# A fused transformer block on one core: compression weights loaded one by one, six residual blocks on GpSimd, and other PSUM banks for value, branch and output chunks

**Trace summary.** One profiled execution on the slowest core, in us unless ns is written; L12 is line 12 of the kernel. 1 busy time (PEld: TensorE's weight loads), 2 busy tenths in 40 slices (PEclk: granted clock), 3 DMA queues, 4 the chain that ended last, 5 costly groups with the idle time before them and its releaser, 6 DMA issues.

```text
span 1746.9 us, 23954 instructions
## 1 busy us (share of the span) xinstructions
PE 1716.4 (98%) x8155; PEld 1400.9 (80%) x8155; DVE 950.1 (54%) x1338; ACT 839.5 (48%) x1269; POOL 55.2 (3%) x103
## 2 busy tenths in 40 slices
PE   7999999999999999999999989999999999999997
PEld 6888877877777888788888768888888888888886
DVE  5544465755555554455765575555444455554455
ACT  5444456655655554434444464444433344444442
POOL 1000010000000002000000000000000000000000
PEclk9999999999999999999999999999999999999999
DMA  7666665655566768657766556665555666655654
GB/s 235 200 189 182 193 187 133 178 163 162 172 170 174 221 199 264 215 176 246 272 228 232 189 171 180 184 188 182 193 194 193 191 189 184 191 183 189 192 191 137
DMA packets 168278, 336.77 MB, mean 193 GB/s; under 512 B 11408, under 2 KB 13664, under 8 KB 167680
## 3 DMA queue, kind: packets, MB, share of 16 engines
q1 hardware_dynamic: 162512, 317.17, 59.0%
q0 software_dynamic: 5552, 18.44, 4.3%
q10 hardware_dynamic: 128, 0.03, 0.0%
HBM read 327.11 MB, written 8.49 MB: 192 GB/s over the span
## 4 chain that ended last, share of the span: by engine, by line
PE 93%; DVE 3%; ACT 2%; DMA 1%; issue 1%; SPq 0%; DVEq 0%; ACTq 0%
PE ps L516 20%; PE ps L518 20%; PE ps L517 20%; PE ps L665 9%; PE ps L666 8%; PE ps L667 8%; PE ps L562 1%; DMA raw<-in_w_in_dram 1%; PE ps L745 1%; PE ps L723 1%; DVE w_lo L1367 1%; PE ps L708 1%; PE ps L705 1%; ACT w_hi L975 1%; ACT logits L1128 1%
## 5 line engine op out<-in xcount | busy, mean ns | idle before, releaser
L1367 DVE TENSOR_TENSOR w_lo<-raw,w_hi 128x1024 fp32r<-128x1024 f32 x576 | 702.7, 1225 | 672.2 <-ACT w_hi L975 654.3
L975 ACT ACTIVATE w_hi<-raw 128x1024 fp32r<-128x1024 f32 x576 | 605.6, 1057 | 627.9 <-PE ps L518 537.6
L516 PE MATMUL ps<-w_hi,h_hi 128*128 128x512 f32 x896 | 353.2, 394 | 3.3 <-DVE h_lo L1439 1.6
L518 PE MATMUL ps<-w_hi,h_lo 128*128 128x512 f32 x896 | 349.9, 391 | 0.0
L517 PE MATMUL ps<-w_lo,h_hi 128*128 128x512 f32 x896 | 349.6, 390 | 0.0
L665 PE MATMUL ps<-w_hi,h_hi 128*128 128x512 f32 (+1 forms) x704 | 279.5, 397 | 2.6 <-DVE w_lo L1367 2.5
L666 PE MATMUL ps<-w_lo,h_hi 128*128 128x512 f32 (+1 forms) x704 | 273.1, 388 | 0.0
L667 PE MATMUL ps<-w_hi,h_lo 128*128 128x512 f32 (+1 forms) x704 | 272.8, 388 | 0.0
L516 PEld LDWEIGHTS ps<-w_hi,h_hi 128*128 128x128 f32 x896 | 168.7, 188 | 40.8 <-DVE h_lo L1439 2.0
L518 PEld LDWEIGHTS ps<-w_hi,h_lo 128*128 128x128 f32 x896 | 168.7, 188 | 35.6
L517 PEld LDWEIGHTS ps<-w_lo,h_hi 128*128 128x128 f32 x896 | 168.9, 188 | 34.2
(11 more groups left out here) (276 smaller groups left out, 1167.3 us busy)
## 6 DMA issues: line engine op xcount, KB each, us to landing
raw<-in_w_in_dram SPq DMA_DIRECT2D x240, 512.0 KB, 3.6
raw<-in_w_up_dram SPq DMA_DIRECT2D x128, 512.0 KB, 3.8
raw<-in_w_down_dram SPq DMA_DIRECT2D x128, 512.0 KB, 3.8
raw<-in_w_out_dram SPq DMA_DIRECT2D x32, 512.0 KB, 4.5
bias<-bias_table POOLq DMA_DIRECT2D x72, 128.0 KB, 3.7
raw<-in_w_branch_b_dram SPq DMA_DIRECT2D x16, 512.0 KB, 5.8
raw<-in_w_branch_c_dram SPq DMA_DIRECT2D x16, 512.0 KB, 5.2
gate_dram<-stage SPq DMA_DIRECT2D x12, 512.0 KB, 6.1
```

What stands on the lines that cost most here:

```text
L516: pe.matmul(acc, hi[:, kc + k, tok], w_hi[:, slot, k, 0:cols], start=a, stop=False)
L518: mm = pe.matmul(acc, lo[:, kc + k, tok], w_hi[:, slot, k, 0:cols], start=False, stop=b)
L975: act.activation(w_hi[:, slot, :, :], raw[:, slot, :, :], ACT.Copy).then_inc(sem("hi_ready"), 1)
L1367: dve.tensor_tensor(w_lo[:, slot, :, :], raw[:, slot, :, :], w_hi[:, slot, :, :].bitcast(F32), ALU.subtract).then_inc(sem("lo_ready"), 1)
```

**Starting point.**

| what | value |
|---|---|
| median of 3 runs | 1747.69 us (1746.37 to 1749.54) |
| profiled execution, its own time | 1748.23 us |
| its span | 1746.9 us |
| TensorE busy | 1716.4 us, 98% |
| VectorE busy | 950.1 us, 54% |
| ScalarE busy | 839.5 us, 48% |
| GpSimd busy | 55.2 us, 3% |
| DMA | mean 193 GB/s |

**Reference program.**

```python
D_MODEL = 2048; SEQ = 256; BATCH = 1; DEPTH = 1; D_FF = 8192
h = rms_norm(x, norm_mix_pre[l])
proj = h @ w_in[l]
a_qkv, b_q, b_kv, b_gate, c_q, c_k, c_v, m_gate = jnp.split(proj, IN_OFFSETS, axis=-1)
o_a = dilated_attention(...)                  # 3 groups of 8 heads, window/dilation
# compressed, selected and window branch; compress() is gelu(blocks @ w1) @ w2, w1: (2048, 256)
o_b = nsa_attention(...)
o_c = diff_attention(...)                     # difference of two softmax maps
g = jax.nn.sigmoid(m_gate.reshape(bsz, seq, N_BRANCHES, D_MODEL))
mixed = (g[:, :, 0] * (o_a @ w_branch_a[l]) + g[:, :, 1] * (o_b @ w_branch_b[l])
         + g[:, :, 2] * (o_c @ w_branch_c[l]))
x = x + rms_norm(mixed @ w_out[l], norm_mix_post[l])
h = rms_norm(x, norm_mlp_pre[l])
u = jnp.square(jax.nn.relu(h @ w_up[l]))
x = x + rms_norm(u @ w_down[l], norm_mlp_post[l])
```

**Modification.** The compression weights' eight loads of 512 KB are spread: six are issued one by one, after slots 125 to 135, and two after slots 138 and 140, once the last attention output is done. The three value chunks become slots -24 to -1 and take their PSUM banks in turn from three banks, as the later chunks do. A set of copies that was made in two slots is spread over five. The three branch products use bank pairs 1, 0, 2 in place of 0, 1, 2, and the first of them no longer waits for ScalarE's last gate. The first three output chunks use bank pairs 0, 1, 2 in place of 0 each time, in unrolled code, and the first up chunk uses bank pair 3. At the middle boundary six of the eight residual blocks are made on GpSimd, each by a multiplication and an addition in place of one fused instruction on VectorE, and GpSimd also makes the `w_lo` of the fourth up unit. VectorE's order there is changed, and its chain for the reciprocal root has three steps after the root in place of five.

```diff
-STAGE_T = {12: 6, 21: 7, 30: 8, 34: 9, 42: 10, 49: 11, 57: 12, 66: 13}
+STAGE_T = {1 - 3 * CH: 5, 12: 6, 21: 7, 30: 8, 35: 9, 42: 10, 49: 11, 57: 12, 66: 13}
 STAGE_CHUNK = {6: 0, 7: 1, 10: 4, 11: 5, 12: 6, 13: 7}
+SLOTS = range(-3 * CH, NSLOT)
+BR_PAIR = [1, 0, 2]
 BLOCKS_AT = [92, 93, 97, 98, 102, 103, 107, 108]
...
-MID_ORDER = [(0, 0), (0, 1), (1, 0), (1, 1), (0, 2), (1, 2), (0, 3), (1, 3)]
-MID_READY = {tb: n + 1 for n, tb in enumerate(MID_ORDER)}
+MID_ORDER = [(0, 0), (0, 1), (0, 2), (1, 0), (1, 1), (1, 2), (0, 3), (1, 3)]
+MID_READY = {(0, 0): ("mid_first", 1), (1, 0): ("mid_first", 2), (0, 1): ("mid_rest", 1), (0, 2): ("mid_rest", 2),
+             (1, 1): ("mid_rest", 3), (1, 2): ("mid_rest", 4), (0, 3): ("mid_rest", 5), (1, 3): ("mid_rest", 6)}
...
+        def load_w1(v, i, slot):
+
+            dst, src = ((w1k, cmp_k_w1), (w1v, cmp_v_w1))[v]
+            pool.wait_ge(sem("unit_used"), XS + slot)
+            pool.dma_start(dst[:, 4 * i:4 * i + 4, :], src.rearrange("l (c p) n -> p (l c) n", p=P)[
+                :, 4 * i:4 * i + 4, :]).then_inc(sem("w1_loaded"), 16)
+
+        pool.wait_ge(sem("scores_ready"), 2 * NPAIR)
+        for v, i, slot in ((0, 2, 125), (1, 1, 127), (0, 0, 129), (0, 1, 131), (0, 3, 133), (1, 0, 135)):
+            load_w1(v, i, slot)
         pool.wait_ge(sem("pv_done"), NPAIR)
-        for dst, src in ((w1k, cmp_k_w1), (w1v, cmp_v_w1)):
-            for i in range(4):
-                pool.dma_start(dst[:, 4 * i:4 * i + 4, :], src.rearrange("l (c p) n -> p (l c) n", p=P)[
-                    :, 4 * i:4 * i + 4, :]).then_inc(sem("w1_loaded"), 16)
+        for v, i, slot in ((1, 2, 138), (1, 3, 140)):
+            load_w1(v, i, slot)
...
+
+        def mid_part(t, b):
+
+            cols = slice(W * b, W * b + W)
+            pool.tensor_scalar(y[:, t, cols], y[:, t, cols], rstd[:, 1, t:t + 1], None, ALU.mult).then_inc(
+                sem("mid_scaled"), 1)
+            name, value = MID_READY[t, b]
+            pool.wait_ge(sem("mid_scaled"), value)
+            pool.tensor_tensor(mid[:, t, cols], y[:, t, cols], mid[:, t, cols], ALU.add).then_inc(sem(name), 1)
+
+        pool.wait_ge(sem("x_again"), 32)
+        pool.wait_ge(sem("evac_v"), V0["up0"] - 2)
+        pool.wait_ge(sem("rstd_steps1"), 6)
+        mid_part(0, 1)
+        mid_part(0, 2)
+        u = U0["up0"] + 3
+        pool.wait_ge(sem("hi_ready"), u + 1)
+        pool.wait_ge(sem("lo_ready"), u)
+        pool.tensor_tensor(w_lo[:, 3, :, :], raw[:, 3, :, :], w_hi[:, 3, :, :].bitcast(F32), ALU.subtract).then_inc(
+            sem("lo_ready"), 1)
+        pool.wait_ge(sem("rstd_steps1"), 12)
+        mid_part(1, 1)
+        mid_part(1, 2)
+        for t in range(2):
+            pool.wait_ge(sem("evac_v"), V0["up0"] - 1 + t)
+            mid_part(t, 3)
...
-                    pe.wait_ge(sem(("evac_v", "evac_s")[t]), (V0, S0)[t]["q_b"])
+                if c == -3:
+                    name, value = taken(-5, t)
+                    pe.wait_ge(sem(name), value)
                 elif t:
                     name, value = taken(c - 1, 0)
                     pe.wait_ge(sem(name), value)
-                elif c == 1:
+                elif c == -2:
...
-        for n in range(NSLOT):
+        for n in SLOTS:
...
         pe.wait_ge(sem("o_split_lo"), 10)
-        pe.wait_ge(sem("evac_s"), S0["branch"])
...
-                chunk(Pos(U0["branch"] + 10 * n + before), BR_UNITS[b], o_hi, o_lo, BR_KC[b], b,
+                chunk(Pos(U0["branch"] + 10 * n + before), BR_UNITS[b], o_hi, o_lo, BR_KC[b], BR_PAIR[b],
                       s0=(10 * n + before) % RING, between=between,
 
-                      free=[[("evac_v", V0["branch"] + 2 * (3 * n + b - 3) + 1 + h if n else 0)] for h in range(2)])
+                      free=[[("evac_v", V0["branch"] + 2 * (3 * n + b - 3) + 1 + h if n else 0),
+                             ("evac_s", S0["branch"] if n == 0 and b == 1 else 0)] for h in range(2)])
...
-                free = [[("evac_v", V0[name] - 5)], [("evac_v", V0[name] - 4)]]
+                free = [[("evac_v", V0[name] + (-3, -5, -1)[i] + h)] for h in range(2)]
...
-            chunk(Pos(U0[name], n, i), n, hi, lo, 0, 0, free=free, between=between, before_last=before_last)
+            chunk(Pos(U0[name], n, i), n, hi, lo, 0, i if name == "out" else 0, free=free, between=between,
+                  before_last=before_last)
...
-        with pe.Fori(1, 3) as i:
+        for i in range(1, 3):
             plain("out", i, CH, h_hi, h_lo)
...
-                pe.wait_ge(sem("mid_ready"), MID_READY[t, g // 2])
+                name, value = MID_READY[t, g // 2]
+                pe.wait_ge(sem(name), value)
...
-        chunk(u3, 4, h_hi, h_lo, 0, 0, free=[[("evac_v", V0["out"] + 5 + t)] for t in range(2)], ends=False)
+        chunk(u3, 4, h_hi, h_lo, 0, 0, free=[[("evac_v", V0["out"] + 1 + t)] for t in range(2)], ends=False)
...
-                    if j == 0:
-                        pe.wait_ge(sem("evac_v"), V0["up0"] - 1 + t)
-                        pe.wait_ge(sem("evac_s"), S0["up0"] - 1 + t)
                     for k in range(UR):
                         kc, tok = UR * j + k, slice(t * P, (t + 1) * P)
-                        pe.matmul(ps[:, t, :], h_hi[:, kc, tok], w_hi[:, j, k, :], start=kc == 0, stop=False)
-                        pe.matmul(ps[:, t, :], h_hi[:, kc, tok], w_lo[:, j, k, :], start=False, stop=False)
-                        mm = pe.matmul(ps[:, t, :], h_lo[:, kc, tok], w_hi[:, j, k, :], start=False, stop=False)
+                        pe.matmul(ps[:, 6 + t, :], h_hi[:, kc, tok], w_hi[:, j, k, :], start=kc == 0, stop=False)
...
                 pe.wait_ge(sem("h_lo2"), 2 * (j + 4) + 2)
-                unit(u + j, j % RING, h_hi, h_lo, UR * j, 0, W, False, j == CH - 1)
...
+            for h in halves:
                 for a in range(2):
                     last = dve.tensor_copy(dup[:, h, first:first + cols // HD, a, :],
                                            stage[:, slot, h, 0:cols].rearrange("p (q n) -> p q n", n=HD)
...
-            double(0, 256, 0).then_inc(sem("dup_ready"), 1)
+            double(0, 256, 0, [0])
+
+        def double_next():
+            double(0, 256, 0, [1]).then_inc(sem("dup_ready"), 1)
+
+        def double_third():
             double(0, 128, 4)
+
+        def v_b_first():
             dve.tensor_copy(v_b[:, :, 0, :], stage[:, 0, :, 384:512]).then_inc(sem("v_b_copied"), 1)
...
-        dve_steps = {24: [double_first], 32: [double_second], 34: [bgate_second], 136: [c_first], 138: [c_second],
+        dve_steps = {24: [double_first], 25: [double_next], 28: [double_third], 30: [v_b_first], 32: [double_second], 34: [bgate_second], 136: [c_first], 138: [c_second],
...
-                dve.tensor_tensor(y[:, t, bass.ds(i * W, W)], ps[:, t, :], gain_row[:, bass.ds(i * W, W)], ALU.mult
+                dve.tensor_tensor(y[:, t, bass.ds(i * W, W)], ps[:, 2 * i + t, :], gain_row[:, bass.ds(i * W, W)], ALU.mult
                                   ).then_inc(sem("evac_v"), 1)
...
-        with dve.Fori(1, 3) as i:
+        for i in range(1, 3):
             out_chunk(i)
...
             dve.wait_ge(sem("evac_s"), S0["up0"] - 1 + t)
             chain("rstd_steps1", [
                 lambda: dve.tensor_reduce(ssq[:, 1, t:t + 1], ssq_parts[:, 1, t, :], AX, ALU.add),
-                lambda: dve.tensor_scalar(mean[:, 1, t:t + 1], ssq[:, 1, t:t + 1], 1.0 / D, EPS, ALU.mult, ALU.add)])
+                lambda: dve.tensor_scalar(mean[:, 1, t:t + 1], ssq[:, 1, t:t + 1], 1.0 / D, EPS, ALU.mult, ALU.add),
+                lambda: dve.tensor_scalar(newton[:, 1, t:t + 1], mean[:, 1, t:t + 1], -0.5, None, ALU.mult)])
 
         def half_second(t):
 
             dve.wait_ge(sem("root1"), t + 1)
-            a, b, c, n = (v[:, 1, t:t + 1] for v in (inv, newton, rstd, mean))
+            a, b, c = (v[:, 1, t:t + 1] for v in (inv, newton, rstd))
             chain("rstd_steps1", [
                 lambda: dve.reciprocal(a, root[:, 1, t:t + 1]),
-                lambda: dve.tensor_tensor(b, a, a, ALU.mult),
-                lambda: dve.tensor_tensor(b, b, n, ALU.mult),
-                lambda: dve.tensor_scalar(b, b, -0.5, 1.5, ALU.mult, ALU.add),
-                lambda: dve.tensor_tensor(c, a, b, ALU.mult)])
+                lambda: dve.scalar_tensor_tensor(b, a, a, b, ALU.mult, ALU.mult),
+                lambda: dve.scalar_tensor_tensor(c, b, 1.5, a, ALU.add, ALU.mult)])
 
         def last_gained(t):
-            if t == 0:
-                dve.wait_ge(sem("half_done"), C0["out"] + 4)
-            else:
-                dve.wait_ge(sem("unit_used"), U0["up0"])
+            dve.wait_ge(sem("evac_s"), S0["up0"] - 1 + t)
             dve.tensor_tensor(y[:, t, 3 * W:4 * W], ps[:, t, :], gain_row[:, 3 * W:4 * W], ALU.mult).then_inc(
                 sem("evac_v"), 1)
 
-        def mid_part(n):
-
-            t, b = MID_ORDER[n]
-            if b == 3:
```

(101 more changed lines are left out.)

**After the run.** The kernel needs nearly the same time, 0.42% less.

| | before | after |
|---|---|---|
| median of 6 runs | 1747.84 us (1746.37 to 1749.88) | 1739.62 us (1737.55 to 1742.86) |
| ratio after to before | | 0.9958, 95% interval 0.9945 to 0.9971 |
| span of the profiled execution | 1746.9 us | 1737.9 us |
| TensorE busy | 1716.4 us | 1713.0 us |
| GpSimd busy | 55.2 us | 78.6 us |

A forecast was written before the change was run, and what follows sets the result against it. TensorE, busy for 98% of the span, was taken to bound the kernel. The terms 4.1 + 1.8 + 0.3 + 2 = 8.2 us gave 1739.5 us, expected between 1734 and 1745 us.

The forecast's parts named there:

- The spread loads: Near the compression loads: one 512 KB load for every two slots, not a burst, gives back the whole 4.1 us.
- The banks of the branch and output chunks: New banks give back about 1.8 us: 1.0 us at scaled output chunks, 0.8 us before the first branch product.
- The value chunks and the spread copies: Value chunks and smaller copies give back 0.5 us at most, entered in the sum as 0.3 us.
- The middle boundary: At the middle boundary, moving VectorE work to GpSimd wins 2 us of TensorE's 5.3 us of waits.
- The strongest story for slower: Middle boundary: slow GpSimd holds VectorE up, costing about 12 us against 6.2 us won elsewhere; 1753 us; chance of slower 0.05.

**Why the total was right and three of its terms were not.**

**The total.** Forecast were 1739.5 us, from four terms that made 8.2 us; measured were 1739.62 us against 1747.84, also 8.2 us by the medians and 7.3 us by the ratio. Three steps missed: the new banks and the value chunks gave more than forecast, and the middle boundary, forecast as 2 us won, became 2.5 us longer. That these nearly cancelled is luck. The main cause of the gain is that TensorE, busy for 98% of the span, stops less often in its stream of products: the new banks and the new slots of the value chunks and copies alone, with the burst and VectorE's old order at the boundary in place, gave a ratio of 0.9970, about 5.2 us. The spread loads alone gave 0.9980, about 3.5 us. Both together, with the boundary's arithmetic left to VectorE in its old order, gave 0.9951, which is their sum within the noise. The whole change gave 0.9958: its edits at the boundary gave some of it back.

**The spread loads: right.** The prediction took 4.1 us for them, 2.5 us for a wait for a weight split and 1.6 us for a lower clock behind it. Alone they gave 3.5 us; put back as a burst in the changed kernel they cost 3.3 us. The mechanism is as forecast: while 4 MB came in from GpSimd's queue, a 512 KB load of the ring took 11.2 us in place of 3.6, with all DMA engines busy (share 1.04), and the ring of four units, about 11 us of work, ran dry. The clock's part was not certain: of three traces with the burst only that of before shows a lower clock there (0.81 and 0.85 in two stretches of 5 us behind 2.5 us idle); waits of 1.3 and 2.6 us elsewhere left it at 1.00. The two parts of the 4.1 us also overlap a little, as 1.6 us of the 27 us that were priced at the lower clock were TensorE's own idle time.

**The banks of the branch and output chunks: right in direction, too small.** The prediction added the waits that the profile listed, 1.0 us for the scaled output chunks and 0.8 us ahead of the first branch product. Putting these banks back in the changed kernel cost 3.7 us by the ratios and 3.0 us in the trace. The reason is visible in the kernel before (timeline of TensorE from the third output chunk to the fourth: start, duration, instruction, idle before):

```profile
992.23 0.39 PE L517 MATMUL ps<-w_lo,h_hi 128*128 128x512 f32 x1
992.45 0.39 PE L518 MATMUL ps<-w_hi,h_lo 128*128 128x512 f32 x1
993.39 0.47 PE L516 MATMUL ps<-w_hi,h_hi 128*128 128x512 f32 x1 [0.55 <-DVE y L1832]
993.69 0.39 PE L517 MATMUL ps<-w_lo,h_hi 128*128 128x512 f32 x1
```

Starts are 0.22 to 0.23 us apart in the stream, but 0.94 and then 0.30 us around this wait. The stop cost (0.94 - 0.23) + (0.30 - 0.23) = 0.78 us, and the row lists 0.55 us: idle time counts only from the end of the last matmul, and the overlap of consecutive matmuls is lost as well. Counted this way, the stops ahead of the second, third and fourth output chunk cost 0.4, 0.7 and 0.8 us in the kernel before and the one ahead of the first branch product 1.1 us, 3.0 us together against the 1.8 us listed; the first of them is not listed at all. The changed kernel has none of the four. "Perfetto Trace Analysis" of the Trainium skill, in "Matmul Optimizations", advises to see that all eight PSUM banks are used. This case agrees so far as going back to one pair of banks for all output chunks, and to the old pairs for the branch chunks, cost 3.7 us.

**The value chunks and the spread copies: too small.** The prediction gave them 0.3 us. The last product of the attention started at 676.8 to 677.8 us in the six kernels that have these edits, and at 678.4 and 679.2 us in the two that have not. Less TensorE's first wait for x, which scatters (6.3 to 7.0 us), this is 670.5 to 671.0 us against 671.9 and 672.4 us, so about 1.4 us are theirs by the traces; no kernel had these edits alone. The step that failed is the price, which was set without a row. The trace of before lists them, 1.7 us together (total, times, longest, in us):

```profile
PE ps L723 <- DVE p_t L1639: 1.1, 1, 1.1
...
PE ps L516 <- DVE stage L1386: 0.4, 1, 0.4
PE ps L692 <- DVE dup L1526: 0.2, 1, 0.2
```

In all six kernels with these edits the first is 0.4 us and the other two are gone, 1.3 us in all.

**The middle boundary: wrong.** The prediction took 2 us as won, on the ground that VectorE sheds six blocks of 0.75 us and a split of 1.22 us. The boundary, from TensorE's first transpose of `mid` to its first of `up_stage`, became 2.5 us longer (39.9 to 42.4 us). The sizes of GpSimd's work were not far off: a block takes 1.57 + 1.28 = 2.85 us where 2.2 was assumed, 3.8 times VectorE's 0.75 us, and the split 2.35 us where 2.5 was. What failed is the assumption that the engines run side by side. GpSimd's scaling of a block, 1.57 us elsewhere, took 3.07 and 2.53 us beside VectorE's splits, and VectorE's last step of the second half's root, on one element per partition, took 2.27 us because it began during GpSimd's split. With only that split given back to VectorE the step took 0.16 us, TensorE's wait for the block behind it fell from 3.26 to 1.14 us, the boundary took 40.7 us, and the kernel reached a ratio of 0.9949. With all of GpSimd's arithmetic put back on VectorE, in the old order, the boundary took 39.8 us. So the move made the boundary longer, 1.7 us of it by the one split; the other 0.8 us belong to the six blocks or to VectorE's new order, which were not told apart. The new banks have no part in it: the kernel with the boundary of 39.8 us has them too. The kernel with GpSimd's part also shows a lower clock behind the long wait (0.71 and 0.61 over 10 us), and the ones without it do not.

"SBUF — State Buffer" of the Trainium skill, in "Who interferes with whom", says that a VectorE instruction with two inputs in SBUF contends with a GpSimd instruction that reads SBUF, as its second input comes through a shared read interface, and that the shared ports are an exclusive lock. These traces agree where the GpSimd instruction has two inputs: the step of the root began 0.09 us after the split and ended within 0.01 us of it. They do not agree where it has one. The residual block on VectorE, also with two SBUF inputs, began 0.47 us into a GpSimd scaling of 1.57 us and still took 0.77 us, in all four traces with that pair. The measurement decides: what held VectorE up here was GpSimd's two-input work.

**The strongest story for slower.** It named this very mechanism, GpSimd holding VectorE up and delivering late, and priced it at 12 us. The mechanism came true, its price was 2.5 us: most of that was one step, the second half's root. That the other blocks on GpSimd were mostly early enough is argued from the short waits of TensorE for them and was not tried.

**What stays open.** The stretch of the compression, from TensorE's first product with `w1k` to its first with `o_hi`, fell from 85.7 to 83.2 us. Of this 0.8 us is the wait ahead of the branch products. The rest is a lower clock between 755 and 765 us (0.66 in one stretch of 5 us before), which is there in four traces whose compression started at 722.6 us or later and absent in four that started it at 721.1 to 721.7 us. It does not hang on the burst, as the kernel with only the spread loads has it too. Whether the start time, another property of these kernels or chance decides was not tried. Chance has a part in the clock as a whole: 39 further executions of the kernel before took 1743.1 to 1750.1 us, the 21 with a mean granted clock of 0.998 took 1743.1 to 1746.7 us, and the 11 with 0.996 took 1747.4 to 1750.1 us. The trace of before is one with 0.996 (1748.23 us), so gains read from it alone can be too large by some 3 us; no trace of a shorter execution of that kernel was kept, and where the clock differs in it is not known.

**What to carry to other kernels.**

Where TensorE is busy for 98%, count the stops, and not only the idle time listed for them: each one also costs the overlap of its neighbours, so free banks at a chunk's end are worth more than the list says. Spread a background load over the stretch ahead of its use instead of issuing it in one burst when the ring that feeds the path is a few units deep. Before VectorE's work goes to GpSimd, look for tiny VectorE steps on the path that read two operands from SBUF: each can last as long as a two-input GpSimd instruction under way, so a long one beside them can cost more than it sheds.

**What was not expected of the hardware.**

A VectorE instruction of 0.16 us lasted 2.27 us beside a GpSimd instruction of 2.35 us, and one of 0.22 us lasted 0.71 us until GpSimd's addition ended. GpSimd's multiplication of a 128x512 block by a column took longer (1.57 us) than its addition of two such blocks (1.28 us), and 2.53 to 3.07 us beside VectorE's splits. A VectorE block with two SBUF inputs was not held up beside that multiplication (0.77 us), though the tiny steps were beside GpSimd's two-input instructions. TensorE's clock fell in some stops of 2.5 to 3.3 us and stayed at 1.00 in others: 2.6 us idle at the burst in one kernel left it at 1.00, 2.5 us in another brought 0.81.
